# The edges of an MLP's two phases reordered, and relu and square of its middle layer as two ScalarE operations in place of one VectorE operation

### What is the reference?

```python
D_MODEL, SEQ, D_FF = 1024, 1024, 4096
...
        x = x + y @ w_out[l]
        xn2 = _rmsnorm(x, norm2_g[l])
        x = x + jnp.square(jax.nn.relu(xn2 @ w_up[l])) @ w_down[l]
    return _rmsnorm(x, final_g)
```

### What does the change do?

In the last of the eight wide steps the seven block products become sixteen plain output tiles, row tile by row tile, each of 12 matmuls accumulated in one bank; that step needs no sums of weights or hidden blocks, so groups 14 and 15 make none. The joins of the partial sums go ahead of and beside that step, and the final norm follows each row tile. In the up phase, relu and square move from one DVE instruction to two ACT instructions, placed between the splits of the next group; `sums_hidden` waits for the fourth block only before its last sum. Ahead of the up phase the work on a row tile takes five DVE instructions in place of seven, cut in three parts around the norm of the next tile; ACT copies the first half's tile as well; tile 6 is turned inside the output projection and not behind the first product; and the fourth sum's last add goes from POOL to DVE. In the down phase the order of the block products and of some loads changes. Buffers move to fit.

```diff
-        UP_ORDER, DN_ORDER, PREP = (1, 5, 2, 6, 7, 3, 4), (1, 6, 2, 5, 7, 3, 4), (0, 2, 3, 1, 4, 5, 6)
+        UP_ORDER, DN_ORDER = (1, 5, 2, 6, 7, 3, 4), (1, 2, 6, 5, 3, 7, 4)
...
+            LAST = WIDE - 1
...
                 def store_sums(g):
+                    if g // 2 == LAST:
+                        sp.wait_ge(u_h, 4 * g + 4)
+                        sp.dma_start(hq_dram[LAST][:, 5:7, g % 2, :], h_part[:, 5:8:2, :]).then_inc(hq_s, 16)
+                        return
                     sp.wait_ge(u_hs, 4 * g + 4)
-                    sp.dma_start(hq_dram[g // 2][:, 3:7, g % 2, :], h_part[:, 3:7, :]).then_inc(hq_s, 16)
+                    sp.dma_start(hq_dram[g // 2][:, 2:7, g % 2, :], h_part[:, 2:7, :]).then_inc(hq_s, 16)
...
                     for t in range(NX):
                         product(1, t)
-                        if 1 <= t < NX - 1:
+                        if t >= 1:
                             turn("2", nx_s2, t - 1, (t - 1) % 2)
...
                     product(0, 1)
-                    turn("2", nx_s2, NX - 2, 0)
+                    turn("2", nx_s2, NX - 1, 1)
                     product(0, 2)
-                    turn("2", nx_s2, NX - 1, 1)
...
+                    def last_product(t, c):
+                        i, row, rows = 28 * LAST + 2 * t + c, t // 4, slice(t % 4 * P, (t % 4 + 1) * P)
...
+                        to = ps[:, (i + 4) % 8, :]
+                        pe.wait_ge(q_add, i - 7)
+                        for m in range(2):
+                            a, b = 2 * row + m, 2 * c + m
+                            for k in range(2):
+                                pe.matmul(to, aq_hi[a][:, k, rows], bq_hi[b][:, k, :], start=m == 0 and k == 0, stop=False)
+                                pe.matmul(to, aq_hi[a][:, k, rows], bq_lo[b][:, k, :], start=False, stop=False)
+                                mm = pe.matmul(to, aq_lo[a][:, k, rows], bq_hi[b][:, k, :], start=False, stop=m == 1 and k == 1)
+                        mm.then_inc(q_mm2, 1)
-                    for w in range(WIDE):
+                    for w in range(LAST):
                         for j in range(7):
                             product(w, j)
+                    for t in range(NX):
+                        for c in range(2):
+                            last_product(t, c)
...
                     for t in range(NX):
                         residual(1, t)
-                        scale_rows("2", x_res[:, t, :], g2_row, nx_s2[t % 2], t)
                         if 1 <= t <= 4:
                             low_rows("2", xn2_hi, xn2_lo, t - 1)
                         elif t > 4:
-                            rows_low(t - 1)
-                    rows_low(NX - 1)
+                            first_rows(t - 1)
+                        mean_square("2", t)
+                        if t > 4:
+                            second_rows(t - 1)
+                        scale_row("2", x_res[:, t, :], g2_row, nx_s2[t % 2], t)
+                        if t > 4:
+                            third_rows(t - 1)
...
-                    dve.wait_ge(u_add, add_no(g, "c11"))
-                    squared(h11).then_inc(u_h, 1)
...
+                def last_down():
...
+                    dve.wait_ge(q_add, 28 * LAST)
+                    for t in range(4):
+                        join(sum6[t], sum1[t])
...
+                    for t in range(NX):
+                        add(t, 0)
+                        if t > 0:
+                            finish(t - 1)
+                        add(t, 1)
+                    finish(NX - 1)
...
+                    def squared(h, what):
+                        act.wait_ge(u_add, add_no(g, what))
+                        act.activation(h, h, ACT.Relu).then_inc(u_relu, 1)
+                        act.wait_ge(u_relu, 4 * g + ("c11", "c22", "c12", "c21").index(what) + 1)
+                        act.activation(h, h, ACT.Square).then_inc(u_h, 1)
...
+                    highs(0, 1)
+                    squared(h11, "c11")
+                    highs(2, 3)
+                    squared(h22, "c22")
+                    highs(4)
+                    squared(h21, "c12")
+                    highs(5)
+                    squared(h12, "c21")
+                    highs(6)
...
                 def sums_hidden(g):
-                    pool.wait_ge(u_h, 4 * g + 4)
+                    pool.wait_ge(u_h, 4 * g + 3)
...
+                    pool.wait_ge(u_h, 4 * g + 4)
                     pool.wait_ge(u_hs, 4 * g + 3)
                     pool.tensor_tensor(hs4, h12, hs2, ALU.subtract).then_inc(u_hs, 1)
...
+                def last_joins(t):
+                    for c, what in ((0, sum6), (0, sum7), (1, sum5), (1, sum7)):
+                        x = x_res[:, 4 + t, 512 * c:512 * (c + 1)]
+                        if what is sum7:
+                            pool.wait_ge(q_join, 4 * t + 2 * c + 1)
+                        pool.tensor_tensor(x, x, what[t], ALU.add).then_inc(q_join, 1)
...
-                sums_hidden(GROUPS - 2)
-                sums_down(0)
-                for w in range(1, WIDE):
+                for w in range(WIDE):
                     sums_down(w)
```

More of the change, by code:

```diff
@@ L239, in build @@
         small = sb("small", [P, SMALL])
+        small_at = nc.sbuf_base - 4 * SMALL
         sel = small[0:36, 0:1024].rearrange("p (n m) -> p n m", n=2 * MH)
@@ L455, in build @@
         h_part = apart("h_part", W2 + 4096, 8, HALF)
-        h11, h12, h22, hs1, hs2, hs3, hs4, h21 = [h_part[:, i, :] for i in range(8)]
-        p1_copy, u_two, u_four = small[:, 0:HALF], small[:, HALF:2 * HALF], small[:, 2304:2304 + HALF]
+        h11, h22, hs1, hs3, hs2, h12, hs4, h21 = [h_part[:, i, :] for i in range(8)]
+        u_two, p1_copy = [apart(name, M2 + 17984 + HALF * i, HALF) for i, name in enumerate(("u_two", "p1_copy"))]
+        u_four = small[:, 2304:2304 + HALF]
         WIDE = D_FF // (2 * FG)
@@ L463, in build @@
         aq_raw, bq_raw = [[xq_raw[n][:, at:at + 2, :] for n in UP_ORDER] for at in (0, 2)]
-        SOURCE = {1: 0, 2: 1, 4: 2, 5: 3, 6: 4, 7: 5, 3: 6}
+        SOURCE = {1: 0, 4: 1, 5: 2, 7: 3, 6: 4, 2: 5, 3: 6}
+        LAST_SOURCE = (0, 5, 6, 1)
         d_raw = apart("d_raw", M2, 4, 2, HALF)
-        spare = apart("spare", M2 + 17984, HALF)
+        spare = small[:, 0:HALF]
         sum1_part = apart("sum1", M2 + 4096, 4, HALF)
@@ L2617, in _ @@
                 load_up(0)
[L2618 to L2621, removed]
+                for g in range(GROUPS - 1):
+                    sp.wait_ge(u_lo, 7 * g + 7)
+                    load_up(g + 1)
                     if g > 0:
                         store_sums(g - 1)
-                    if g + 1 < GROUPS:
-                        store_hidden(g)
+                    store_hidden(g)
+                store_sums(GROUPS - 2)
                 sp.wait_ge(u_lo, 7 * GROUPS)
@@ L2630, in _ @@
                 load_down(0, 1)
-                for j in range(1, 7):
+                for j in range(1, 5):
                     load_hidden(0, j)
                 store_hidden(GROUPS - 1)
+                for j in range(5, 7):
+                    load_hidden(0, j)
                 store_sums(GROUPS - 1)
@@ L2638, in _ @@
                     load_hidden(w, 0)
+                    load_hidden(w, 1)
                     sp.wait_ge(t_sum, 4 * w - 1)
@@ L2641, in _ @@
                     load_down(w, 0)
+                    load_hidden(w, 2)
+                    load_hidden(w, 3)
+                    if w < LAST:
+                        load_hidden(w, 4)
                     sp.wait_ge(t_sum, 4 * w)
-                    sp.wait_ge(q_lo, 9 * w - 1)
+                    sp.wait_ge(q_lo, 9 * w - 2)
                     load_down(w, 1)
-                    for j in range(1, 7):
-                        load_hidden(w, j)
+                    if w < LAST:
+                        load_hidden(w, 5)
+                        load_hidden(w, 6)
                 def store(t, u):
@@ L3033, in scale_rows, with scale_row @@
                 def scale_rows(n, x, row, out, t):
+                    mean_square(n, t)
+                    scale_row(n, x, row, out, t)
+                def scale_row(n, x, row, out, t):
                     s = norm_sems[n]
-                    mean_square(n, t)
                     dve.wait_ge(s["rs"], t + 1)
@@ L3289, in rows_low @@
[L3289 to L3294, removed]
+                        dve.tensor_tensor(t1, top, t1, ALU.subtract).then_inc(t_row, 1)
@@ new lines, in first_rows, with second_rows @@
+                        dve.wait_ge(t_high, high_t(n, "x22"))
+                        dve.tensor_tensor(xq_lo[3][:, :, at], bottom, xq_hi[3][:, :, at].bitcast(F32), ALU.subtract).then_inc(t_row, 1)
+                    def second_rows(t):
+                        u, n, at = t % 2, t - 4, slice((t - 4) * P, (t - 3) * P)
+                        bottom = ps[:, 2 * u + 1, :].rearrange("p (k q) -> p k q", k=4)
```

(204 more changed lines are left out.)

80 lines of the change are left out of this document (35 added, 45 removed).

### What did one profiled run look like?

How to read it: one execution, slowest core, us unless ns; L and a number is a source line. 1 busy time by engine, 2 the same in 40 slices (tenths; PEclk the granted TensorE clock), 3 DMA queues, 4 the chain that set the end, 5 groups by cost and what they waited for, 6 DMA issues and landing times. The chain is left out here.

```text
span 2786.6 us, 37933 instructions
## 1 busy us (share of the span) xinstructions
PE 2614.4 (94%) x14936; PEld 2159.8 (78%) x14936; DVE 1758.1 (63%) x2677; ACT 1058.1 (38%) x1999; POOL 861.1 (31%) x582
## 2 busy tenths in 40 slices
PE   6999999999998999999989989999998999889995
PEld 4789888888866798888878768856686877668884
DVE  4312575676544413766765546868648787789998
ACT  3201233666522311335656334278613222233332
POOL 0000100234531001101326400046104656577665
PEclk8999999999999999999999999999999999999998
DMA  7322222136565222321264421100301434454441
GB/s 281 97 87 82 80 76 80 38 92 213 181 233 208 96 77 71 99 80 49 63 216 158 167 98 47 40 16 1 144 1 57 158 134 163 166 184 152 145 159 68
DMA packets 182255, 317.23 MB, mean 114 GB/s; under 512 B 29138, under 2 KB 110724, under 8 KB 174016
## 3 DMA queue, kind: packets, MB, share of 16 engines
q1 hardware_dynamic: 160928, 300.08, 31.9%
q10 hardware_dynamic: 21152, 14.75, 1.7%
HBM read 237.04 MB, written 72.50 MB: 111 GB/s over the span
## 5 line engine op out<-in xcount | busy, mean ns | idle before, releaser
L1026 PE MATMUL ps<-xn_hi_sb,ft_hi_sb 128*128 128x512 f32 (+1 forms) x720 | 264.0, 367 | 1.0 <-DVE ft_lo_sb L1477 1.0
L1027 PE MATMUL ps<-xn_lo_sb,ft_hi_sb 128*128 128x512 f32 (+1 forms) x720 | 263.2, 366 | 0.0
L1028 PE MATMUL ps<-xn_hi_sb,ft_lo_sb 128*128 128x512 f32 (+1 forms) x720 | 262.9, 365 | 0.0
L978 PE MATMUL ps<-tm_hi_sb,xn_hi_sb 128*128 128x512 f32 (+2 forms) x608 | 216.0, 355 | 14.8 <-DVE xn_lo_sb L1391 6.7
L980 PE MATMUL ps<-tm_hi_sb,xn_lo_sb 128*128 128x512 f32 (+2 forms) x608 | 213.3, 351 | 0.0
L979 PE MATMUL ps<-tm_lo_sb,xn_hi_sb 128*128 128x512 f32 (+2 forms) x608 | 213.1, 350 | 0.0
L2285 POOL TENSOR_TENSOR arena_sb<-arena_sb 128x1024 f32<-128x1024 f32 x10 | 25.9, 2591 | 418.7 <-ACT arena_sb L2000 418.7
L1026 PEld LDWEIGHTS ps<-xn_hi_sb,ft_hi_sb 128*128 128x128 f32 x720 | 136.8, 190 | 23.4 <-DVE ft_lo_sb L1477 1.4
L1027 PEld LDWEIGHTS ps<-xn_lo_sb,ft_hi_sb 128*128 128x128 f32 x720 | 136.9, 190 | 21.6
L1028 PEld LDWEIGHTS ps<-xn_hi_sb,ft_lo_sb 128*128 128x128 f32 x720 | 136.8, 190 | 21.7
L2081 ACT ACTIVATE arena_sb<-ps,neg_max_sb 128x640 f32<-128x640 f32 (+1 forms) x144 | 109.3, 759 | 103.7 <-DVE neg_max_sb L1644 97.7
(11 more groups left out here) (491 smaller groups left out, 7505.4 us busy)
## 6 DMA issues: line engine op xcount, KB each, us to landing
arena_sb<-in_w_ft SPq DMA_DIRECT2D x44, 512.0 KB, 3.3
arena_sb<-mqk_dram SPq DMA_DIRECT2D x36, 512.0 KB, 3.7
arena_sb<-x_dram SPq DMA_DIRECT2D x33, 512.0 KB, 7.0
arena_sb<-in_w_ada SPq DMA_DIRECT2D x16, 1024.0 KB, 9.0
u_raw_sb<-in_w_up SPq DMA_DIRECT2D x16, 1024.0 KB, 4.9
hq_dram<-h_part_sb SPq DMA_DIRECT2D x16, 1024.0 KB, 4.1
d_raw_sb<-in_w_down SPq DMA_DIRECT2D x16, 1024.0 KB, 5.6
xn_raw_sb<-hq_dram SPq DMA_DIRECT2D x32, 512.0 KB, 3.6
```

The lines of the kernel that those rows point to most:

```text
L978: pe.matmul(at, hi, tm_hi[b][:, k, :], start=k == 0, stop=False)
L1026: pe.matmul(to, hi, xn_hi_flat[:, k, at:at + size], start=k == 0, stop=False)
L1027: pe.matmul(to, hi, xn_lo_flat[:, k, at:at + size], start=False, stop=False)
L1028: mm = pe.matmul(to, lo, xn_hi_flat[:, k, at:at + size], start=False, stop=k == KT - 1)
```

### How long did it take before?

| | us |
|---|---|
| median of 3 runs | 2787.88 (2782.99 to 2789.32) |
| profiled execution, its own time | 2788.39 |
| its span in the trace | 2786.6 |
| PE busy, share of the span | 2614.4 (94%) |
| DVE busy | 1758.1 (63%) |
| ACT busy | 1058.1 (38%) |
| POOL busy | 861.1 (31%) |

### Faster or slower?

Run time went up by 0.83%.

The changed kernel takes 2808.47 us (2807.59 to 2812.96, 4 runs), the kernel before 2786.48 us in the same rounds: a ratio of 1.0083, 95% interval 1.0065 to 1.0100. It is slower by about 22 us.

What follows compares the result with a forecast made beforehand. PE was taken to bound the MLP; gains of 10 us at the up phase's start, 14 at the turn, 15 at the end and 2 within groups summed to 41 us, giving 2747 us, between 2735 and 2765.

Steps and rivals of the forecast that it cites:

- three edges: Up phase's start, turn to the down phase, and the end behind PE's last matmul: where PE's lost time could be won.
- The step that failed: MLP, PE busy all 220 us: time to win only at PE's waits, lower clocks behind them, and behind its last matmul.
- The way to slower that it named: Up phase: ACT's in-order squares delay next splits, 4 us in each of 15 groups, 60 us lost; slower had chance 0.02.
- The start of the up phase and its groups: Up phase: 10 us back at its start from less DVE work, 2 us within the groups from smaller waits.
- The turn to the down phase and the seven steps behind it: Up-to-down turn: 22 us lost as loads wait for POOL's hidden sums; without those sums, 14 us back.
- The end: Behind PE's last matmul: a 29.4 us tail shrinks, last step grows 5.4 us; 15 us back.
- the 9 us behind the last matmul: Kernel's end: only one tile's add, square, root, scale and store stand behind PE, about 9 us.

### Why was the prediction wrong?

It forecast 2747 us, a gain of 41 us at three edges; the kernel came out 22 us slower. **The main cause is one load in the middle of the down phase**: the second half of each wide step's weights was moved in SyncE's list behind a hidden operand's load that waits until the fifth block product of the step before is done. DVE's list has the split of that half ahead of the adds of the fifth product, so DVE stood there 4.5 us in the first step and 9.0 to 11.5 us in each of the next five, the PSUM banks were not freed, and PE waited 4.6 to 7.3 us for them in each of the six steps, and once more, 0.8 to 2.1 us, some 15 us later; the granted clock over the stretch was 0.93 where it had been 1.00. The seven wide steps ahead of the last took 328.0 us in place of 281.4. With that load alone put back, PE's wait for those adds fell from 41.7 to 5.3 us and the kernel took 2766.4 us beside 2793.6 for the kernel before on the same chip (ratio 0.9898); with the late load alone put into the kernel before, that kernel took 2847.4 us (ratio 1.0192).

**The step that failed** is the first one: "Only where it waits, or runs on a lower clock behind a wait, is there time to win, and behind its last matmul." It was used as if nothing could be lost elsewhere, so the steps in the middle of the down phase stood in the sum at nothing; they lost 46.6 us. The row that it rested on, PE busy 220 of 220 us there, says also that DVE was busy 218 of them. An engine that full, which frees the banks that PE writes next, can stand only a little before PE waits too: DVE stood 9.0 to 11.5 us in a step, and PE waited 4.6 to 7.3 us. And the diff did reorder what DVE waits for: the block products, the loads, and the weight operand that comes second. The forecast named three edges and passed over those lines of the diff.

**The way to slower that it named** gave 2807 us, within 2 us of the measured time, and was yet the wrong one; that the number is so near is chance. It had ScalarE's squares hold back the splits of the next group, at 4 us a group. In the changed kernel PE waits 0.9 us in the whole up phase. With the load early and the squares put back on DVE the kernel is not faster but 56 us slower, so in the new arrangement ScalarE's squares are needed.

**The mechanisms at the edges held, their sum did not.** With the load put back, the trace gives 28.5 us of the 41. The terms of the sum against it:

- The start of the up phase and its groups: 10 and 2 us were forecast, 17.1 measured (the 19.8 us up to the first down matmul, less the 2.7 us by which the wait just ahead of that matmul fell, from 8.2 to 5.4). By the starts of the groups in PE's timeline 8.9 us of it lie ahead of the second group and 8.2 us in the groups from there on, so the start was sized about right and the groups far too low. The groups had not been at PE's pace: 1069 matmuls in 250 us make 19.6 us for a group's 84, where the changed kernel, with 879 in 200 us, makes 19.1.
- The turn to the down phase and the seven steps behind it: 14 us were forecast, about 4 measured: 2.7 us at that wait and 1.0 in the steps. The loads do come early now, but relu, square and the first splits still take 5.4 us behind the last up product, as forecast; then come two more waits of 2.3 and 1.7 us where the kernel before had two of 6.3 and 3.0, with the granted clock at 0.91 from 2460 to 2480 us, and in each of five later steps 0.7 us of waiting for banks that the old order did not have.
- The end: 15 us were forecast, 7.7 measured. The longer last step cost 5.4 us, as worked out from its 24 more matmuls. The mis-sized term is the 9 us behind the last matmul: it took 16.3 us with the load put back and 17.6 without. By the trace with the load put back, DVE begins the last step with sixteen joins of partial sums, so the first tile is scaled 18.6 us into it. GpSimd's list has four joins between the inverse roots of one row tile and the next, so the first four tiles are scaled 6.6 us apart where PE makes one in 5.4, and the later ones 3.9 us apart. When PE stops, three tiles are still to be scaled (in the kernel as changed a fourth has just begun), and then the last one's store; the forecast had one. No run took these joins away, so this is read from the trace alone.

GpSimd's timeline in the kernel as changed shows that pace (the root of a tile at L3881, then the four joins at L3984 that the next root stands behind):

```profile
2764.44 0.55 POOL L3881 TENSOR_TENSOR stat_sb<-stat_sb,minus_half_sb 128x1 f32<-128x1 f32 x1 [5.00 <-DVE stat_sb L3052]
2764.96 1.28 POOL L3984 TENSOR_TENSOR arena_sb<-arena_sb,u_two_sb 128x512 f32<-128x512 f32 x1
2766.32 4.77 POOL L3984 TENSOR_TENSOR arena_sb<-arena_sb,h_part_sb 128x512 f32<-128x512 f32 x3
2771.05 0.55 POOL L3881 TENSOR_TENSOR stat_sb<-stat_sb,minus_half_sb 128x1 f32<-128x1 f32 x1
```

### What carries over to other kernels?

A load's place in its queue is a dependence: whatever stands ahead of it and waits is waited for by everything that needs the load. When a diff reorders loads in a steady loop, find for each load the event that now lets it go, add its time to land, and compare that with the place of its first reader in that reader's list and with what stands behind that reader, above all the adds that free PE's banks. A stage that looks like no gain because PE is full can still lose time, and a high share of busy time of the engine that frees PE's banks (99% for DVE here) is the warning.

### What was not expected of the hardware?

DVE's split of a 128x1024 operand, with both inputs in SBUF, took 1.2 us while GpSimd stood and 2.2 to 3.4 us, in most cases 3.4, while GpSimd ran its own sums, in the down phase of the kernels before and after; DVE's adds with one input in PSUM took 0.67 to 0.69 us either way. The Trainium skill's GPSIMD Engine Reference (1. Specifications) says that GpSimd shares its SBUF interfaces with VectorE and contends with instructions that have two SBUF inputs; the traces here agree. So DVE's busy time grows with how its list happens to lie beside GpSimd's, and a busy share of 99%, as DVE had in the down phase of the kernel before, holds time in which it was slowed.
